# Local attention: both heads of a pair transposed in a row, into separate banks

**Profile.** One profiled execution on the slowest core, in us unless ns is written; L12 is line 12 of the kernel. 1 busy time (PEld: TensorE's weight loads), 2 busy tenths in 40 slices (PEclk: granted clock), 3 DMA queues, 4 the chain that ended last, 5 costly groups with the idle time before them and its releaser, 6 DMA issues. The chain is left out here.

```text
span 1330.4 us, 17108 instructions
## 1 busy us (share of the span) xinstructions
PE 1281.2 (96%) x6042; PEld 732.6 (55%) x6042; DVE 610.1 (46%) x1519; ACT 354.8 (27%) x931; POOL 154.7 (12%) x257
## 2 busy tenths in 40 slices
PE   6999999999999999999999999999999999999996
PEld 3555655565666565444455556566556656444442
DVE  0132276345566553433443326654456646244438
ACT  1121266334433211000012205654344311000001
POOL 2210120000000110000132003000000012000015
PEclk9999999999999999999999999999799999999999
DMA  9976997599011589999693048322001149999966
GB/s 357 363 248 223 342 339 255 211 353 299 32 64 64 223 336 390 366 366 369 238 359 119 27 164 301 136 102 77 27 33 64 64 151 356 390 372 367 368 258 240
DMA packets 125440, 313.15 MB, mean 235 GB/s; under 512 B 9882, under 2 KB 58426, under 8 KB 112688
## 3 DMA queue, kind: packets, MB, share of 16 engines
q1 hardware_dynamic: 90896, 243.13, 50.2%
q0 software_dynamic: 12848, 45.39, 9.0%
q10 hardware_dynamic: 21616, 23.60, 5.3%
HBM read 232.14 MB, written 80.71 MB: 235 GB/s over the span
## 5 line engine op out<-in xcount | busy, mean ns | idle before, releaser
L795 PE MATMUL ps<-ring,big 128*128 128x384 f32 (+2 forms) x640 | 230.7, 520 | 1.5 <-DVE big L1778 1.3
L795 PEld LDWEIGHTS ps<-ring,big 128*128 128x128 f32 x640 | 120.3, 190 | 104.3 <-issue 63.7
L876 PE MATMUL ps<-ring,arena 128*128 128x512 f32 x384 | 169.3, 594 | 1.9 <-ACT arena L1411 1.9
L502 PEld LDWEIGHTS ps<-consts,arena 128*128 128x128 f32 (+2 forms) x880 | 103.7, 143 | 84.7 <-issue 51.5
L716 PE MATMUL ps<-ring,big 128*128 128x512 f32 x320 | 143.0, 599 | 0.9
L569 PE MATMUL ps<-arena 64*128 64x128 f32 (+5 forms) x576 | 140.9, 437 | 2.4 <-ACT ring L1223 1.4
L502 PE MATMUL ps<-consts,arena 128*128 128x128 f32 (+2 forms) x880 | 129.6, 278 | 11.4 <-ACT arena L1232 3.8
L1232 ACT ACTIVATE arena<-ps 128x384 f32<-128x384 f32 (+3 forms) x140 | 69.0, 493 | 228.2 <-PE ps L502 228.2
L876 PEld LDWEIGHTS ps<-ring,arena 128*128 128x128 f32 x384 | 71.2, 190 | 83.1 <-issue 83.1
L569 PEld LDWEIGHTS ps<-arena 64*128 64x128 f32 (+1 forms) x576 | 76.4, 198 | 56.3 <-issue 48.5
L716 PEld LDWEIGHTS ps<-ring,big 128*128 128x128 f32 x320 | 59.0, 190 | 70.5 <-issue 66.4
(11 more groups left out here) (237 smaller groups left out, 1485.3 us busy)
## 6 DMA issues: line engine op xcount, KB each, us to landing
ring<-in_w_mod SPq DMA_DIRECT2D x40, 1024.0 KB, 11.9
ring<-in_w_up SPq DMA_DIRECT2D x22, 1024.0 KB, 9.4
ring<-in_w_gate SPq DMA_DIRECT2D x22, 1024.0 KB, 6.6
slots<-zeros ACTq DMA_DIRECT2D x8, 2560.0 KB, 14.8
slots<-zeros SPq DMA_DIRECT2D x8, 2560.0 KB, 20.3
arena<-in_w_down SPq DMA_DIRECT2D x16, 1024.0 KB, 12.0
arena<-slots SPq DMA_DIRECT2D x30, 512.0 KB, 5.7
slots<-arena POOLq DMA_DIRECT2D x30, 512.0 KB, 9.4
```

The source lines that it names most:

```text
L502: return pe.transpose(out, in_, ident)
L795: mm = pe.matmul(ps[:, c, 0:CHUNKS[c][1]], hT[:, s, k, :], slot[c][:, k, 0:CHUNKS[c][1]], start=(k == 0), stop=(k == KD - 1))
L876: mm = pe.matmul(ps[:, b, :], xgT[:, b, k * P:(k + 1) * P], w_gu[q][:, :, k, :], start=(k == 0), stop=(k == KD - 1))
```

**Starting point.**

| what | value |
|---|---|
| median of 3 runs | 1328.55 us (1327.17 to 1332.22) |
| the profiled execution | 1332.39 us, span 1330.4 us |
| PE (TensorE matmul) busy | 1281.2 us, 96% |
| PEld (its weight loads) busy | 732.6 us, 55% |
| DVE (VectorE) busy | 610.1 us, 46% |
| ACT (ScalarE) busy | 354.8 us, 27% |
| transposes from the arena (L502) | 129.6 us in 880 instructions |
| ScalarE's copies of turned rows to the arena (L1232) | 69.0 us in 140 instructions |

**Reference program.**

```python
def window_attention(q, k, v, k_ctx, v_ctx, sink, scale):
    ...
    s_loc = jnp.einsum('bnqkgd,bnskd->bnkgqs', qb, kb).astype(jnp.float32) * scale
    s_loc = jnp.where(mask[None, :, None, None], s_loc, MASK_VALUE)
    s_ctx = jnp.einsum('bnqkgd,bpkd->bnkgqp', qb, k_ctx).astype(jnp.float32) * scale
    ...
    p = jax.nn.softmax(jnp.concatenate([s_loc, s_ctx, sk], axis=-1), axis=-1)
    ...
    o = jnp.einsum('bnkgqs,bnskv->bnqkgv', p_loc, vb) + jnp.einsum('bnkgqp,bpkv->bnqkgv', p_ctx, v_ctx)

def neighbourhood_attention(q, k, v, k_ctx, v_ctx, rpb, scale):
    ...
    p = jax.nn.softmax(jnp.concatenate([s_loc, s_ctx], axis=-1), axis=-1)
    o = (jnp.einsum('brhqs,brshv->brqhv', p[..., :n_loc].astype(v.dtype), vg)
         + jnp.einsum('brhqp,bphv->brqhv', p[..., n_loc:].astype(v.dtype), v_ctx))
```

**Patch.** For pairs 0 to 7 head h is turned into bank 4 + h. The scores of the short pairs move to banks 0 and 1, one for each head, and from pair 13 on head 1 is turned into banks 2 and 3. For pairs 0 to 7 and 14 to 19 both heads are turned in a row ahead of the step's scores; pair 13 keeps the order of before with the new bank. The wait ahead of a turn then names the copy of the pair before instead of the latest copy.

```diff
--- before.py
+++ after.py
@@ -124,8 +124,10 @@
         self.full, self.free = full, free
         self.number, self.freed, self.jobs, self.frees = {}, {}, 0, 0
 
-    def take(self, pe, key, frees=1, fulls=1):
-        if self.frees:
+    def take(self, pe, key, frees=1, fulls=1, after=None):
+        if after is not None:
+            pe.wait_ge(self.free, self.freed[after])
+        elif self.frees:
             pe.wait_ge(self.free, self.frees)
         self.jobs += fulls
         self.frees += frees
@@ -493,6 +495,20 @@
 
             return (n, 0) if n == 1 or phase == 2 else (3, n - 3)
 
+        SHORT = min(p for p, pr in enumerate(PAIRS[2]) if pr["n"] == 1)
+        WIDE = min(p for p, pr in enumerate(PAIRS[2]) if pr["kind"] == "na")
+        APART = SHORT - 3
+
+        def score_bank(phase, p, h):
+
+            return h if phase == 2 and p >= SHORT else 2 * h
+
+        def turned(phase, p, h, w):
+
+            if phase == 2 and p < WIDE:
+                return ps[:, 4 + h, 0:w]
+            return two(2, w) if phase == 2 and p >= APART and h else two(4, w)
+
         block = ctx.enter_context(nc.Block())
 
 
@@ -566,7 +582,7 @@
                             pe.wait_ge(nmax_done, base + 2 * (p - 1) + h + 1)
                     for n, (at, lo, hi) in enumerate(parts):
                         for h in halves:
-                            mm = pe.matmul(two(2 * h)[:, at:at + hi - lo], queries(pr, h), keys(pr, h, lo, hi),
+                            mm = pe.matmul(two(score_bank(phase, p, h))[:, at:at + hi - lo], queries(pr, h), keys(pr, h, lo, hi),
                                            start=(at % 512 == 0), stop=True, skip_group_check=True)
                             if n == len(parts) - 1 or pr["kind"] == "na":
                                 mm.then_inc(S[h].full, 1)
@@ -574,10 +590,15 @@
                 def turn(p, h):
                     n = pairs[p]["n"]
                     a, d = split(phase, n)
-                    T.take(pe, ("p", L, phase, p, h), frees=2 if d else 1)
+                    after = None
+                    if phase == 2 and (0 < p < WIDE or p > APART):
+                        after = ("p", L, phase, p - 1, h)
+                    if phase == 2 and (p, h) in ((0, 1), (APART, 1)):
+                        after = ("p", L, phase, p - 1, 1) if p else ("xp", L, TILES - 1)
+                    T.take(pe, ("p", L, phase, p, h), frees=2 if d else 1, after=after)
                     pe.wait_ge(pn_done, base + 2 * p + h + 1)
                     for j in range(n):
-                        o = two(4)[:, j * P:(j + 1) * P] if j < a else ps[:, 5, (j - a) * P:(j - a + 1) * P]
+                        o = turned(phase, p, h, n * P)[:, j * P:(j + 1) * P] if j < a else ps[:, 5, (j - a) * P:(j - a + 1) * P]
                         mm = transpose(o, pb[phase][:, p % DEEP, h, j * P:(j + 1) * P])
                     mm.then_inc(T.full, 1)
 
@@ -597,15 +618,18 @@
                     if phase == 4:
                         ranks(L, s - 1)
                     if phase == 2:
+                        together = turning and (s - 3 < WIDE or s - 3 > APART)
                         if turning:
                             turn(s - 3, 0)
+                        if together:
+                            turn(s - 3, 1)
                         if s == 3:
                             spin(7, 3)
                         if s < len(pairs):
                             scores(s, (0, 1))
                         if s < 2:
                             spin(7, 4)
-                        if turning:
+                        if turning and not together:
                             turn(s - 3, 1)
                         if s == len(pairs) + 1:
                             pe.wait_ge(nmax_done, base + 2 * len(pairs))
@@ -1229,7 +1253,7 @@
                     act.wait_ge(T.full, T[("p", L, phase, p, h)])
                     if p >= 2:
                         act.wait_ge(O.full, O[("o", L, phase, p - 2)])
-                    act.activation(pt[phase][p % 2][h][:, 0:a * P], two(4, a * P), ACT.Copy).then_inc(T.free, 1)
+                    act.activation(pt[phase][p % 2][h][:, 0:a * P], turned(phase, p, h, a * P), ACT.Copy).then_inc(T.free, 1)
 
                 def outputs(p):
                     pr = pairs[p]
@@ -1833,7 +1857,7 @@
                             dve.wait_ge(bias_done, 4 * L + pr["heads"][h] + 1)
                             dve.wait_ge(step["dve"], kept[h])
                             least = stat["m2"][:, column(p, h)]
-                        dve.tensor_tensor_reduce(pb[phase][:, p % DEEP, h, 0:w], two(2 * h, w), pr["mask"][h], -1.0, least,
+                        dve.tensor_tensor_reduce(pb[phase][:, p % DEEP, h, 0:w], two(score_bank(phase, p, h), w), pr["mask"][h], -1.0, least,
                                                  ALU.add, ALU.min, stat["nm"][:, column(p, h)]).then_inc(nmax_done, 1)
 
                 def copy(p, h):
```

**Effect.** Run time went down by 1.1%.

The kernel takes 1315.59 us (median of 4 runs, 1314.53 to 1316.83) against 1328.15 us before (4 runs), a ratio of 0.9894 with a 95% interval of 0.9877 to 0.9911. That is 12.6 us less, about 6.3 us a layer, where the prediction had 4.0 us a layer.

The account below looks back on a forecast made before the run. TensorE was taken to set the pace in local attention, held by one hand-over to ScalarE's copy. Savings of 1.4 us (banded pairs) and 2.6 us (rest) made 4.0 us a layer, 8 us in both: 1320.8 us, range 1316.5 to 1326.5 us.

Parts of the forecast that it names:

- the main cause: Local attention: second head's transposes wait for ScalarE's copy of the first; separate banks save 8 us in both layers.
- The failed step: Local attention steps: only place and bank of instructions change, and gaps shrink to the 0.17 us of a line change.
- The banded sum: First layer, banded pairs: gaps above 0.17 us sum to about 1.8 us, of which 1.4 us was taken.
- pairs 8 to 12: First layer's local attention: their waits of 0.8 to 0.9 us each stay.
- The late sum: First layer, from pair 13 on: gaps above 0.17 us sum to 2.8 us, of which 2.6 us was taken.
- The discount: Local attention: ScalarE is busy 7.96 of 10 us, so part of the wait returns later, leaving 4.0 us a layer.
- The other side: Local attention: scores start 0.5 us later; 28 steps cost 14 us against 8 us gained, 1334.6 us; chance of slower 0.04.

Follow-up runs that it names:

- the three profiles above: Profiles of the kernel before, of the whole change, and of the change from pair 13 on alone (pairs 0 to 7 as before), which took 1320.95 us, ratio 0.9932.

**Why the prediction was wrong, and where it was right.**

The forecast was 1320.8 us with a range of 1316.5 to 1326.5 us; measured were 1315.59 us against 1328.15 us before. It took 4.0 us off each layer, 8 us in all (which from 1328.55 us makes 1320.6 us); measured were 12.6 us. The direction and the main cause were right, the size was not.

**The main cause, as forecast.** The second head's transposes (its "turn") no longer wait for ScalarE to empty the banks that they share with the first head's. With the new banks alone, in the old order, the kernel took 1319.57 us against 1329.42 us, and 4.33 us of the 5.96 us saved in the first layer's local attention were there. The 3.1 us that TensorE's matmuls waited for these copies fell to nothing. Both turns ahead of the scores without the new banks cost 32.5 us: 1361.95 us.

**The failed step: "changes no instruction but its place and its bank", with a gap of 0.17 us left at each second turn.** The place has a price of its own. With both turns in a row, ahead of the scores, a banded step takes 3.11 us; with the same banks and the scores between the turns it takes 3.26 us, though neither waits. That is 0.15 us for each of 11 steps a layer, some 1.65 us a layer and 3.3 us in all, and the forecast had none of it. The gap of 0.17 us was not shrunk to but removed: the weights of eight transposes now load one behind the other.

```profile
189.59 0.85 PEld L518 LDWEIGHTS ps<-consts,arena 128*128 128x128 f32 x8 [0.17 <-ACT arena L1256]
```

The kernel before already shows what the gap belongs to: three transposes followed by other full-array matmuls hold TensorE for 0.35 us,

```profile
167.95 0.52 PE L502 MATMUL ps<-consts,arena 128*128 128x128 f32 x3
168.30 1.03 PE L507 MATMUL ps<-zeros 128*128 128x256 f32 x4
```

and three followed by scores, which use the array in halves of 64 rows, hold it for 0.48 us:

```profile
184.50 0.55 PE L502 MATMUL ps<-consts,arena 128*128 128x128 f32 x3
184.98 0.92 PE L569 MATMUL ps<-arena 64*128 64x384 f32 x4
```

So the price goes with the change of the array's shape: full transposes, 64-row scores and 64-column value products follow one another, and a step had four such changes and now has three. The Trainium skill, "TensorEngine Tiling (Array Packing)", section Tiling Modes, Key Properties, states it: "Changing tiling mode (not just tile) drains the TensorE". The traces agree: 0.13 us for the change from transposes to scores in these rows, 0.15 us for the one change that a step lost. Whether the running out of the matmuls or the weight load behind it takes this time, no run separates.

**The waits were counted on the wrong row, and the errors partly cancelled.** The forecast summed the gaps ahead of weight loads, less 0.17 us each: 1.8 us for the banded pairs, 2.8 us from pair 13 on. With the banks alone these parts gave 0.86 and 3.47 us.

The banded sum is wrong already as a sum. The gaps ahead of second turns there are 0.36, 0.26, 0.76, 1.11 and 0.90 us, which makes 2.5 us above 0.17 us. The 0.90 us is pair 7's, the last banded pair; the forecast gave pairs 8 to 12 gaps of "0.8 to 0.9 us", and theirs are 0.76 to 0.78 us. And behind wide scores 0.76 us of a gap are no loss: they stay when the wait is gone, as the scores run on while their weights are already in. So the 1.11 us were worth 0.35 us, the 0.90 us were worth 0.14 us, the 0.76 us nothing, and pairs 8 to 12 never waited.

The late sum was too small, mainly at the end. From the start of the last modulation products (which run beside local attention), behind which only short turns, copies and outputs follow one another, the stretch fell with the banks alone from 13.42 us (242.48 to 255.90 us) to 11.72 us (239.93 to 251.65 us): 1.70 us, where the three gaps there were counted at 1.2 us. The two turns of pairs 17 to 19 stand in a row even in the old order, as no scores are left, so their gaps of 0.56 to 0.60 us went to nothing and not to 0.17 us. Pair 19, before:

```profile
251.77 0.33 PE L502 MATMUL ps<-consts,arena 128*128 128x128 f32 x1
252.47 0.33 PE L502 MATMUL ps<-consts,arena 128*128 128x128 f32 x1 [0.37 <-ACT arena L1232]
```

and with the banks alone, both turns in one row:

```profile
248.11 0.44 PE L518 MATMUL ps<-consts,arena 128*128 128x128 f32 x2
```

Pair 13, for which the forecast took 0.83 us, gave 0.87 us with the whole change (3.93 to 3.06 us). That the two parts together came near the counted waits, 4.33 us against 4.6 us, is luck: one part was half, the other a quarter more.

**The discount didn't come.** Some 0.6 us a layer were taken off because ScalarE was busy 7.96 of 10 us and would make TensorE wait a step later. It is now busy 8.63 of 10 us in that window, and TensorE's matmuls wait for it nowhere in local attention. A turn now waits for a copy that is a whole step old, and in steps of 3.1 us that copy was always done in time.

**The other side.** The scores do start some 0.4 us later within a step, and the delay does reach ScalarE: between 160 and 255 us its exponentials waited 8.9 us for VectorE's mask, in place of 2.0 us. TensorE needs them only three steps later and shows no wait for them. Without the banks this loop was real and cost 15.6 us in one layer, 14.3 us of it up to pair 12 and some 3.7 us of that at a lower clock; so the risk was well named, and it was the banks that took it away.

The terms for the first layer: 4.6 us of gaps counted and 0.6 us taken off made 4.0 us; measured were 4.33 us for the waits and 1.63 us for the order.

**What to carry to other kernels.**

Give each half of a pair its own PSUM bank first, and then put matmuls that use the array in the same shape side by side: here the first was worth 4.3 us a layer, the second 1.6 us more, and the second without the first was a loss. Look for TensorE's waits on its matmul rows, and price a step from one start to the next: the matmul rows showed 3.1 us of waits where 4.33 us were gained, and the gap ahead of a weight load behind wide matmuls was no wait. Compare stretches inside two traces, not their spans, when the clock's dips differ.

**What the hardware showed unexpectedly.**

A change of the array's shape between transposes and scores cost TensorE 0.13 to 0.15 us at full clock even where both neighbours were ready.

The lower clock at the start of dense attention differs from execution to execution in length: 0.86, 0.91 and 0.83 on average over 60 us in the three profiles above. It moved the profiled spans by several microseconds, as much as the parts of this change are worth.
